# Encoder layer on eight cores: the rows of each weight transfer stored in another order

**Profile.** One profiled execution on the slowest core, in us unless ns is written; L12 is line 12 of the kernel. 1 busy time (PEld: TensorE's weight loads), 2 busy tenths in 40 slices (PEclk: granted clock), 3 DMA queues, 4 the chain that ended last, 5 costly groups with the idle time before them and its releaser, 6 DMA issues.

```text
span 842.4 us, 11141 instructions; the slowest of 8 cores (835.9 to 842.4 us)
## 1 busy us (share of the span) xinstructions
PE 742.4 (88%) x4178; PEld 593.5 (70%) x4178; DVE 642.3 (76%) x893; ACT 509.2 (60%) x705; POOL 57.5 (7%) x95
## 2 busy tenths in 40 slices
PE   8999999999999999897969998877978877877774
PEld 8799999999889998575747666545644654545542
DVE  4777788776864755659989999778877877876876
ACT  4655655533453555356848887666766766666663
POOL 2110102412001030000000000000000000000000
PEclk9799999999999999899979999999999999999999
DMA  8335555556676689959999999999999999999990
GB/s 231 137 127 156 194 158 171 173 156 164 201 227 225 195 273 332 342 191 289 341 345 332 329 346 332 338 344 324 342 345 321 340 337 336 332 343 332 337 335 33
DMA packets 49767, 225.49 MB, mean 268 GB/s; under 512 B 6413, under 2 KB 7469, under 8 KB 37373
## 3 DMA queue, kind: packets, MB, share of 16 engines
q1 hardware_dynamic: 47009, 218.28, 78.5%
q0 software_dynamic: 2704, 6.50, 2.7%
HBM read 219.81 MB, written 4.94 MB: 267 GB/s over the span
## 4 chain that ended last, share of the span: by engine, by line
DMA 37%; PE 33%; DVE 23%; ACT 5%; issue 2%; SPq 0%; ACTq 0%; DVEq 0%
DVE w_lo L419 17%; PE bank L441 16%; DMA region_ext<-in_w 16%; PE bank L473 5%; ACT w_hi L412 3%; DMA kc<-in_w 3%; DMA region_x<-in_w 3%; DMA region_vn<-in_w 3%; DMA region_z<-in_w 3%; DMA region_cv<-in_w 3%; DMA region_t<-in_w 3%; DMA raw<-in_w 3%; PE bank L650 1%; DVE region_cv L895 1%; PE bank L1129 1%
## 5 line engine op out<-in xcount | busy, mean ns | idle before, releaser
L473 PE MATMUL bank<-w_hi,xst 128*128 128x512 f32 x448 | 196.5, 439 | 45.1 <-DVE w_lo L419 39.6
L419 DVE TENSOR_TENSOR w_lo<-raw,w_hi 128x1024 fp32r<-128x1024 f32 x130 | 157.4, 1226 | 77.4 <-ACT w_hi L412 76.3
L412 ACT ACTIVATE w_hi<-raw 128x1024 fp32r<-128x1024 f32 x130 | 135.0, 1054 | 109.7 <-PE bank L441 50.1
L441 PE MATMUL bank<-xs,w_hi 128*128 128x272 f32 x1024 | 199.7, 294 | 0.8 <-ACT region_x L1722 0.8
L473 PE MATMUL bank<-w_lo,xst 128*128 128x512 f32 x448 | 180.3, 402 | 0.0
L441 PEld LDWEIGHTS bank<-xs,w_hi 128*128 128x128 f32 x1024 | 162.3, 190 | 1.7 <-ACT region_x L1722 0.9
L473 PEld LDWEIGHTS bank<-w_hi,xst 128*128 128x128 f32 x448 | 86.7, 194 | 104.8 <-DVE w_lo L419 74.9
L441 PE MATMUL bank<-xs,w_lo 128*128 128x272 f32 x512 | 148.7, 290 | 0.0
L473 PE MATMUL bank<-w_hi,xs 128*128 128x512 f32 x240 | 108.4, 452 | 30.4 <-DVE w_lo L419 26.6
L473 PE MATMUL bank<-w_lo,xs 128*128 128x512 f32 x240 | 98.7, 411 | 0.0
L441 PEld LDWEIGHTS bank<-xs,w_lo 128*128 128x128 f32 x512 | 97.0, 190 | 0.0
(11 more groups left out here) (374 smaller groups left out, 974.2 us busy)
## 6 DMA issues: line engine op xcount, KB each, us to landing
raw<-in_w SPq DMA_DIRECT2D x100, 512.0 KB, 4.6
region_ext<-in_w SPq DMA_DIRECT2D x26, 1024.0 KB, 25.9
raw<-in_w SPq DMA_DIRECT2D x15, 1024.0 KB, 22.8
region_t<-in_w SPq DMA_DIRECT2D x15, 1024.0 KB, 23.3
region_vn<-in_w SPq DMA_DIRECT2D x15, 1024.0 KB, 24.6
over_xs<-in_w SPq DMA_DIRECT2D x28, 512.0 KB, 21.2
region_x<-in_w SPq DMA_DIRECT2D x13, 1024.0 KB, 25.2
region_z<-in_w SPq DMA_DIRECT2D x17, 512.0 KB, 22.1
```

The source lines that it names most:

```text
L412: nc.scalar.activation(w_hi[:, g % SPLIT, :], slots[SLOT[g]], ACT.Copy).then_inc(sem("w_high"), 1)
L419: nc.vector.tensor_tensor(w_lo[:, g % SPLIT, :], slots[SLOT[g]], w_hi[:, g % SPLIT, :], ALU.subtract)\
L441: last = nc.tensor.matmul(bank[tile % 2][:, 0:KV], w[:, g % SPLIT, c], x[:, k, :], start=(k == 0 and j == 0), stop=(k == KD - 1 and j == 2))
L473: last = nc.tensor.matmul(bank[b % 2][:, :], rows[:, k, :], w[:, g % SPLIT, c], start=(first and u == 0 and w is w_hi), stop=(g == LAST_PI ...
```

**Old kernel.**

| quantity | value |
|---|---|
| timed runs, median (range) | 850.03 us (848.35 to 855.04) |
| the profiled execution's own time | not recorded apart from the three timed runs |
| span of the profile, slowest core (all cores) | 842.4 us (835.9 to 842.4) |
| TensorE matmuls busy | 742.4 us (88%) |
| VectorE busy | 642.3 us (76%) |
| ScalarE busy | 509.2 us (60%) |
| moved by the transfer engines | 225.49 MB, mean 268 GB/s |
| share of weight and other hardware-queue packets | 78.5% of 16 engines' span |
| granted TensorE clock, cores | 0.952 to 0.969 |

**Task.**

```python
def layer(x):                                   # x (tokens, 2048)
    proj = x @ w_in                             # q, k, v, gates, z of 8 attention and 8 delta-rule heads
    h = concat(forgetting_attention(proj), gated_delta_rule(proj)) @ w_out
    x = layer_norm(alpha * x + h)
    return layer_norm(alpha * x + (silu(x @ w_gate) * (x @ w_up)) @ w_down)   # d_ff = 5632
```

**Change tried.** The 128 rows of a transfer (row = what one partition gets, 4 KB or 8 KB) are stored in another order. Partition 4m + i reads stored row 32i + m, for i from 0 to 3 and m from 0 to 31; before, partition p read stored row p. The host lays the rows out to match, so each partition holds the same data as before. Number, order and size of the transfers stay.

```diff
@@ -527,7 +527,8 @@
                 home, at = homes[unit[0]]
                 at_g = slice(g * P * PW, (g + len(unit)) * P * PW)
-                sp.dma_start(home[:, at:at + len(unit) * PW], d["w"][at_g].rearrange("(p c) -> p c", p=P))\
+                rows = d["w"][at_g].rearrange("(i m c) -> m i c", i=4, m=P // 4)
+                sp.dma_start(home[:, at:at + len(unit) * PW], rows)\
                     .then_inc(sem(f"w_loaded{unit[0]}"), 16)
@@ -1947,7 +1948,7 @@
     w = w[[NATURAL.index(p) for p in PIECE_OF]]
-    w = np.concatenate([w[g:g + len(unit)].transpose(1, 0, 2).reshape(-1) for g, unit, _ in TRANSFERS])
+    w = np.concatenate([w[g:g + len(unit)].transpose(1, 0, 2).reshape(P // 4, 4, -1).transpose(1, 0, 2).reshape(-1) for g, unit, _ in TRANSFERS])
```

**Forecast.** The prediction took the transfer engines to bound the kernel from about 500 to 826 us; half of a 2.7% higher rate there would take 4.3 us off 850.0 us, giving 846 us, with a range of 826 to 858 us.

**Effect.** Slower: a run takes 1.7% more time than it did.

The change made the kernel slower. The median of four runs was 863.60 us (861.63 to 866.15), against 850.00 us for four runs of the kernel before (848.35 to 855.04); the ratio is 1.0168, with a 95% interval of 1.0136 to 1.0200. Timed again later, the change took 866.34 us against 851.46 us, ratio 1.0183 (1.0164 to 1.0201).

What follows compares the result with a forecast made beforehand.

Steps and rivals of the forecast that it cites:

- The stretch from about 500 us to the end is bound by the transfers: From about 500 to 826 us the transfer engines bound the kernel: share 1.00 at 335 and 336 GB/s, 109.5 MB.
- the early part is not touched: Before about 400 us the change can hardly pay: from 60 to 150 us PE is busy 88.35 of 90 us.
- The change removes no byte, no issue and no wait.: Across all transfers: each partition still gets one contiguous row of 4 or 8 KB; no gain from fewer transfers.
- Each engine takes a block of eight partitions: In each transfer, if so, the sixteen engines read rows eight apart before and two apart after, in 512 or 1,024 KB.
- The sum: Over 326 us from about 500 us: half of a possible 8.6 us is 4.3 us off, 850.0 to 845.7 us.
- What can move is only the speed at which memory answers.: In the transfer-bound stretch only the rate could change, from 336 GB/s up to the best short slices' 345 GB/s.
- half of 2.7% gained over 326 us: In the transfer-bound stretch: 2.7% more rate would take 8.6 us off; half of it, 4.3 us, was the estimate.
- All of a gain in the rate reaches the end.: At the end: all 4.3 us count, since a 524,288-byte piece takes 1.56 us to transfer and DVE needs 1.22 us.
- The way to the other side: Over 326 us: rows 8 or 16 KB apart collide in memory, 4% off the rate adds 13.6 us, giving 864 us.
- The chance of 0.18 for slower by over 1%: For the whole kernel time: slower by over 1% 0.18, against faster by over 1% 0.32 and within 1% 0.50.

**Why the prediction was wrong.**

The time fell outside the range of 826 to 858 us. The main cause, as far as the runs show it: the new order confines every group of four partitions to one row in eight of the stored weights, and with that the sixteen transfer engines, which share each transfer, no longer keep step. A transfer counts only when its last part has landed. From 700 to 800 us the first and the last part of a transfer arrive 17.0 us apart, before 5.1 us; and what the slowest engines are behind is paid at the end, where they work nearly alone (transfer share 0.18 from 830 to 840 us on the slowest core). When one unused row was stored after every 32, which moves a group's place and leaves neighbours to be read at once, the spread was 5.5 us and the time 1.0018 of the time before, in place of 1.0168. That the place causes the drift is shown by such runs; what in the memory is uneven is not.

Point by point:

- *The stretch from about 500 us to the end is bound by the transfers, and the early part is not touched.* Right. From 500 to 800 us the transfer share is 0.97 to 1.00 after as well, and from 60 to 150 us TensorE is busy 89.03 of 90 us.
- *The change removes no byte, no issue and no wait.* Right in the counts: 49,767 packets and 225.49 MB in both. The shortest issue of a transfer became 207 ns longer (534 for 327 ns), because the new order needs a pattern of three dimensions. With that pattern and the old order of rows the kernel took 1.0013 of the time before, so this is a small part.
- *Each engine takes a block of eight partitions, so the engines read rows eight apart before and two apart after.* A premise that no row shows. By the page cited below it is two groups of four partitions, and then the engines start four rows apart before and one apart after. The sum did not use it; the way to the slower side did, and neither spacing explains the loss, as the last point says.
- *"What can move is only the speed at which memory answers."* This is the step that failed. The prediction treated sixteen engines as one stream with one rate, and its sum was a change of that rate, half of 2.7% gained over 326 us. The rate over 500 to 800 us is the same within 1% (336.6 and 334.5 GB/s, and 332.9 GB/s with the pattern alone), and of the packets on the slowest core those of 8 KB became quicker (388 to 370 ns) and those of 4 KB slower (192 to 203 ns). What moved is how evenly the engines are served, which the sum had no term for. The 210th megabyte lands at a mean 803.5 us, with the pattern alone at 805.1 us; the last 7.6 MB then take 31.6 us in place of 24.0 us.
- *All of a gain in the rate reaches the end.* Not tested: there was no gain.
- *The way to the other side: rows close together, read at one time, collide, 4% off the rate, 864 us.* The time is almost that one, and by chance. The rate did not fall by 4%, and closeness is not the cause: with neighbouring rows still read at once but one unused row after every 32 the loss was 0.2%, and with rows stored 9 apart from group to group, whose place modulo 8 stays, it was 1.0%. The chance of 0.18 for slower by over 1% was too low because this way was thought of as a loss of rate alone.

How an engine is tied to a row is in no trace here, since the sixteen arrivals carry no engine's number. The Trainium skill, page "DMA: Bandwidth & Descriptors", section "The descriptor swizzle", says that a transfer to 128 partitions is split so that an engine writes two groups of four neighbouring partitions. By that, engine and place go together as follows: before, an engine read four adjacent rows in a row (16 KB, or 32 KB for a pair of pieces), so it met four of every eight places; after, it read four rows that are 32 rows apart, and then four more 8 rows on, all with the same remainder by 8. The runs fit this: the loss came when the rows of a group of four partitions share a remainder within a transfer (the change 1.7 to 1.8%; each transfer's start moved on by one row 0.9%; rows stored 9 apart from group to group and 8 apart within a group 1.0%), and not when they cover two (1.0014) or four (1.0013 with an unused row after each group of four adjacent rows, 1.0018 with one after every 32). Whether the engines divide a source pattern of three dimensions in the same way is not shown. With eight neighbouring partitions for an engine it would meet two remainders of eight after the change, and the runs would fit that too, so they show the effect of the place for a group of partitions and not which engine reads it.

Two things stay open. When the start of each transfer moved on by a row and all else stayed, the loss was 0.9%, half of it; why a fixed place within one transfer is enough for that half was not isolated. And with rows 9 apart from group to group and 8 within a group, so that the place stays but neighbours and the step of 128 KB (32 rows of 4 KB) are gone, 1.0% was left of 1.8%; whether the period is longer than 8 rows or the step adds its own share was not tried. A step alone does not do it: with two adjacent rows for a group and 64 rows (256 KB and more) between neighbouring partitions the time was 1.0014. What part of the memory a place stands for is not shown by any run.

Why the metric pays more than the mean: the slowest core loses more than its neighbour. With the change timed again, the cores of a pair differ by 10.1 to 20.4 us, and with the pattern alone by 4.2 to 5.6 us; the quicker ones (845.2 to 850.1 us) still end where cores of the kernel with the pattern alone do (843.3 to 850.5 us). The Trainium skill, page "HBM Reference", section "Specifications (TRN2)", says that the two cores of a memory domain share its bandwidth. The traces agree as far as they go, if cores 0 and 1, 2 and 3 and so on are such pairs: the gap is between the two of a pair, not between the halves of the chip (medians 856.0 and 855.2 us). Over seven executions of the change, cores 0 and 1, 2 and 3, 4 and 5, 6 and 7 end a mean 11.0 us apart, cores 1 and 2, 3 and 4, 5 and 6, 7 and 0 only 7.1 us, and in 27 of 28 pairs one core ends before the mean of all eight and the other behind it. With the pattern alone the two of a pair end a mean 3.7 us apart. That the two compete was not tested with one of them silent.

**What to carry to other kernels.**

When a transfer is split over parallel engines, the last part counts, not the mean rate. Look at the spread between the first and the last arrival of one transfer, and at the transfer share in the last tens of microseconds, before judging a layout by GB/s. A layout in which each engine's rows fall on the same remainder of a power of two, transfer after transfer, can let the engines drift apart while the rate looks unchanged; let each engine cover two or more adjacent rows, or store unused rows inside the transfer; here one after every 32 rows took the loss away, and one after each transfer only half of it. Here the engines' backlog cost next to nothing while the queue was long (the 210th megabyte at 803.5 us, and at 805.1 us without the new order) and was paid at the end.

**What was not expected of the hardware.**

- The engines' drift lives only in a full queue: 0.9 us between the first and the last of sixteen arrivals from 60 to 250 us, 17.0 us from 700 to 800 us.
- It has a sharp edge: when a group of four partitions reads one row in eight of the stored ones the cost is 1.7 to 1.8%, when it reads two adjacent rows 0.14%, which cannot be told from nothing (0.9997 to 1.0032).
- The pattern of three dimensions raised the shortest issue of a transfer from 327 to 534 ns, whatever the order in memory.
- On the slowest core (7) the rate rose to 414 GB/s from 820 to 830 us, above the 330 to 333 GB/s of the long stretch, while its neighbour (6) moved 35 GB/s in that part of its own span, being all but done.
